# Both convolutions, five key decays and the sample copies moved from VectorE to GpSimd in an eight-core decoder layer

**Profiler page.** One profiled execution on the slowest core, in us unless ns is written; L12 is line 12 of the kernel. 1 busy time (PEld: TensorE's weight loads), 2 busy tenths in 40 slices (PEclk: granted clock), 3 DMA queues, 4 the chain that ended last, 5 costly groups with the idle time before them and its releaser, 6 DMA issues.

```text
span 757.4 us, 9612 instructions; the slowest of 8 cores (743.1 to 757.4 us)
## 1 busy us (share of the span) xinstructions
PE 716.8 (95%) x3654; PEld 488.3 (64%) x3654; DVE 592.3 (78%) x673; ACT 509.7 (67%) x580; POOL 24.2 (3%) x37
## 2 busy tenths in 40 slices
PE   4898999999989999999999999999998999999983
PEld 4766777776757776775756666777765655566541
DVE  5547675689699687988879887697877798999775
ACT  4486657675567855666697686677757776676663
POOL 3000000002000000001000000000000010000001
PEclk9999999999999999999999999999999999999997
DMA  8978999999999999999999999999999989999994
GB/s 231 266 206 190 234 234 282 299 321 272 257 299 301 262 294 281 302 294 315 336 319 317 279 318 296 305 296 306 309 289 327 333 301 312 296 315 335 322 316 161
DMA packets 61890, 218.30 MB, mean 288 GB/s; under 512 B 6997, under 2 KB 7253, under 8 KB 61834
## 3 DMA queue, kind: packets, MB, share of 16 engines
q1 hardware_dynamic: 60156, 213.54, 93.3%
q0 software_dynamic: 1296, 3.47, 1.6%
q10 hardware_dynamic: 392, 0.67, 0.4%
HBM read 214.68 MB, written 2.98 MB: 287 GB/s over the span
## 4 chain that ended last, share of the span: by engine, by line
PE 64%; DMA 17%; DVE 8%; ACT 5%; issue 3%; SPq 2%; ACTq 0%; DVEq 0%
PE bank L676 44%; DMA raw<-w_all 14%; PE bank L617 8%; PE bank L700 4%; DVE low L1307 4%; DMA raw<-w_q_k 3%; ACT high L879 3%; SPq L419 2%; PE bank L582 2%; ACT junk L861 1%; PE bank L719 1%; PE bank L734 1%; PE bank L778 1%; PE bank L773 1%; DVE decay L1353 1%
## 5 line engine op out<-in xcount | busy, mean ns | idle before, releaser
L1307 DVE TENSOR_TENSOR low<-raw,high 128x1024 fp32r<-128x1024 f32 x392 | 466.6, 1223 | 123.0 <-ACT high L879 118.1
L879 ACT ACTIVATE high<-raw 128x1024 fp32r<-128x1024 f32 x392 | 407.3, 1059 | 185.7 <-DMA raw<-w_all 116.6
L676 PE MATMUL bank<-low,x_hi 128*72 128x512 f32 (+1 forms) x448 | 141.0, 396 | 6.8 <-DVE low L1307 5.9
L676 PE MATMUL bank<-high,x_hi 128*72 128x512 f32 (+1 forms) x448 | 140.9, 395 | 0.9 <-ACT high L879 0.8
L676 PE MATMUL bank<-high,x_lo 128*72 128x512 f32 (+1 forms) x448 | 139.7, 393 | 0.0
L676 PEld LDWEIGHTS bank<-low,x_hi 128*72 128x72 f32 (+1 forms) x448 | 61.7, 142 | 52.8 <-DVE low L1307 17.0
L676 PEld LDWEIGHTS bank<-high,x_lo 128*72 128x72 f32 (+1 forms) x448 | 63.5, 142 | 40.1
L676 PEld LDWEIGHTS bank<-high,x_hi 128*72 128x72 f32 (+1 forms) x448 | 61.9, 142 | 37.6 <-ACT high L879 3.5
L617 PE MATMUL bank<-all_hi,high 128*128 128x260 f32 x256 | 53.9, 293 | 5.2 <-ACT high L879 5.2
L617 PE MATMUL bank<-all_lo,high 128*128 128x260 f32 x256 | 53.2, 291 | 0.0
L617 PEld LDWEIGHTS bank<-all_hi,high 128*128 128x128 f32 x256 | 42.4, 197 | 8.0 <-ACT high L879 6.4
(11 more groups left out here) (252 smaller groups left out, 713.7 us busy)
## 6 DMA issues: line engine op xcount, KB each, us to landing
raw<-w_all SPq DMA_DIRECT2D x352, 512.0 KB, 10.9
raw<-w_q_k SPq DMA_DIRECT2D x32, 512.0 KB, 10.4
h_rows<-x_rows SPq DMA_DIRECT2D x4, 1024.0 KB, 14.6
raw<-x_ah SPq DMA_DIRECT2D x8, 512.0 KB, 11.2
state<-s POOLq DMA_DIRECT2D x4, 512.0 KB, 11.6
state_s<-state SPq DMA_DIRECT2D x4, 512.0 KB, 14.9
final_g<-final_g SPq DMA_DIRECT2D x2, 288.0 KB
own_rows<-x_rows SPq DMA_DIRECT2D x2, 256.0 KB, 5.7
```

The costliest lines, as they stand in the source:

```text
L676: mm = MM(bank[0:rows, 2 * PAIR[name] + n, :], lhs, (hi, lo)[wp][:, n * HW:(n + 1) * HW], start=(k == 0 and a == 0), stop=(k == KT - 1 and ...
L879: A(high[s % HIS][:, :], raw[slot][:, :], ACT.Copy).then_inc(hi_ready, 1)
L1307: V.tensor_tensor(low[slot][:, :], raw[slot][:, :], high[s % HIS][:, :].bitcast(F32), ALU.subtract).then_inc(lo_ready, 1)
```

**Timings so far.**

| what | before |
| --- | --- |
| median of 3 runs (lowest, highest) | 762.03 us (758.63, 762.75) |
| the profiled execution: its time, span of its slowest core | 759.2 us, 757.4 us |
| spans of the 8 cores | 743.1 to 757.4 us |
| TensorE busy | 716.8 us, 95% of the span |
| VectorE busy | 592.3 us, 78% |
| ScalarE busy | 509.7 us, 67% |
| GpSimd busy | 24.2 us, 3% |
| HBM traffic over the span | 287 GB/s |
| chain of waits: TensorE, DMA, VectorE, ScalarE | 64%, 17%, 8%, 5% |
| `low` subtractions on VectorE | 392, mean 1.223 us |
| convolution on VectorE | 10 operations, 7.7 us in all, at 275.4 to 279.4 and 297.3 to 301.3 us |
| decays of the other rows' keys, L1379 | 8 operations, mean 0.619 us, the first five at 318.0 to 320.8 us |
| sample copies, L1511 | 8 operations, 1.2 us in all, at 498.1 to 499.3 us |
| `x_lo<-x_g,x_hi` of 128x296 on VectorE, L1238 | 4 operations: shortest 0.456, longest 0.922 us |
| `u_row` written (L1447), first and second half | ends at about 171 and 225 us |
| first use of conv (`z_t`, L1486), of the decayed keys by TensorE (L734) | 302.6 us, 364.9 us |

**Reference program.**

```python
h = rmsnorm(x, norm_g)
ga, gb, cB, cC, cx, cg, q, k, v, gg, lr = split(h @ w_in)          # 512 prompt rows + 8 sequences of 8 sample rows, D = 2048
u = cC * cx
conv = sum(u_pad[:, j:j + L] * conv_w[j] for j in range(3))        # depthwise, width 3
branch_a = (cB * conv * silu(cg)) @ w_branch_a
log_a = log_sigmoid(lr @ w_alpha2 + b_alpha) / 16
# gated linear attention: S_t = diag(alpha_t) S_{t-1} + k_t^T v_t, o_t = q_t S_t
branch_b = (rmsnorm(o) * silu(gg)) @ w_branch_b
x = x + (sigmoid(ga) * branch_a + sigmoid(gb) * branch_b) @ w_out
y = rmsnorm(x)
```

**Patch.** GpSimd gets, in its own program order, `convolve(0)` and `convolve(1)` (each after its part of u_t is written and the two small stores of u are issued), then the decays of key blocks 0 to 4, and, after the loads of two states, the eight sample copies. The same operations leave VectorE, which keeps the decays of key blocks 5 to 7, all of them now at under(15). `make_z` gets a wait on `conv_ready`.

```diff
@@ -48,6 +48,7 @@
 UNIT = 2 * W
 HALF = W * 4
 HIS = 5
+POOL_KEYS = 5
 NSLOT = 8
 
 
@@ -311,7 +312,7 @@
         res_in, fin_in = [sem(f"res_in{n}") for n in range(2)], [sem(f"fin_in{n}") for n in range(2)]
         y_sum, y_sq, y_mean, y_root, y_weighted, y_rstd, y_done, y_out = (
             sem(n) for n in ("y_sum", "y_sq", "y_mean", "y_root", "y_weighted", "y_rstd", "y_done", "y_out"))
-        dve_self, act_self = sem("dve_self"), sem("act_self")
+        dve_self, act_self, pool_self = sem("dve_self"), sem("act_self"), sem("pool_self")
 
         def pair_of(name, rows):
             return bank[0:rows, 2 * PAIR[name]:2 * PAIR[name] + 2, :].rearrange("p b c -> p (b c)")
@@ -362,8 +363,8 @@
         AT_SOFT, AT_LOGS, AT_OWN = (under(5), under(5) + 4, under(6), under(6) + 4), (under(7), under(7) + 5), under(8)
         AT_SUMS = (under(9),) * 3 + (under(9) + 4,) + (under(10),) * 3 + (under(10) + 4,)
         AT_QROWS, AT_Q = END["q"] + 4, POS["k", 5] + 1
-        AT_EXPS, AT_CONV = (under(10) + 6, under(10) + 8), (under(12), under(13))
-        AT_OTHERS = (under(14),) * 5 + (under(15),) * 3
+        AT_EXPS = under(10) + 6, under(10) + 8
+        AT_OTHERS = {j: under(15) for j in range(POOL_KEYS, NJ)}
         AT_CX = [cover(END[f"cx{half}"] + 4) for half in range(2)]
         AT_U, AT_SIG = ([cover(END[f"{name}0"] + 4), END[f"{name}1"] + 4] for name in ("cc", "cg"))
         AT_P = [END[f"cb{half}"] + 4 for half in range(2)]
@@ -432,6 +433,31 @@
 
         @block.gpsimd
         def _(pool):
+            count = [0]
+
+            def link(ins):
+
+                count[0] += 1
+                ins.then_inc(pool_self, 1)
+                pool.wait_ge(pool_self, count[0])
+
+            def convolve(half):
+
+                pool.wait_ge(u_states, 1)
+                pool.wait_ge(u_saved, half + 1)
+                k0 = half * KT // 2
+                ks = slice(k0, k0 + KT // 2)
+                w = vecs[:, V_CW:V_CW + 3 * KT].rearrange("p (k j) -> p k j", j=3)
+
+                def tap(j):
+                    return u_t[:, ks, j:j + NX], w[:, ks, j:j + 1].to_broadcast([P, KT // 2, NX])
+
+                link(nc.gpsimd.tensor_tensor(conv[:, ks, :], *tap(0), ALU.mult))
+                for j in (1, 2):
+                    link(nc.gpsimd.tensor_tensor(conv_tmp[:, :, :], *tap(j), ALU.mult))
+                    link(nc.gpsimd.tensor_tensor(conv[:, ks, :], conv[:, ks, :], conv_tmp[:, :, :], ALU.add))
+                pool.sem_inc(conv_ready, 1)
+
             pool.dma_start(vecs[:, :], vecs_d).then_inc(vecs_in, 16)
 
             for half in range(2):
@@ -456,6 +482,12 @@
                 pool.wait_ge(u_ready, half + 1)
                 pool.dma_start(conv_p_d[:, c], u_row[OWN - 2:OWN, :]).then_inc(conv_out, 16)
                 pool.dma_start(conv_s_d[:, c], u_row[NR - 2:NR, :]).then_inc(conv_out, 16)
+                convolve(half)
+
+            for j in range(POOL_KEYS):
+                pool.wait_ge(k_saved, j + 1)
+                pool.wait_ge(e_ready, 1 + j // (NJ // 2))
+                nc.gpsimd.tensor_tensor(oth_k[:, j, :], oth_k[:, j, :], decay_of(j), ALU.mult).then_inc(kd_ready, 1)
 
             pool.wait_ge(piece_done, END["k"] + 1)
             pool.dma_start(first[:, :], first_d).then_inc(first_in, 16)
@@ -469,6 +501,11 @@
 
             load_state(2)
             load_state(3)
+            pool.wait_ge(ah_high, 1)
+            for dst, frm in ((ah_hi, x_hi), (ah_lo, x_lo)):
+                for h in range(H):
+                    ins = nc.gpsimd.tensor_copy(dst[:, :, h, OWN:NR], frm[:, :, OWN:NR].bitcast(F32))
+            ins.then_inc(ah_smp, 1)
             pool.wait_ge(piece_done, END["ah"] + 1)
             load_state(0)
             load_state(1)
@@ -1461,24 +1498,9 @@
                 dve.wait_ge(p_ready, half + 1)
                 dve.sem_inc(freed(f"cb{half}")[0], 1)
 
-            def convolve(half):
-                dve.wait_ge(u_saved, half + 1)
-                dve.wait_ge(u_states, 1)
-                k0 = half * KT // 2
-                ks = slice(k0, k0 + KT // 2)
-                w = vecs[:, V_CW:V_CW + 3 * KT].rearrange("p (k j) -> p k j", j=3)
-
-                def tap(j):
-                    return u_t[:, ks, j:j + NX], w[:, ks, j:j + 1].to_broadcast([P, KT // 2, NX])
-
-                link(V.tensor_tensor(conv[:, ks, :], *tap(0), ALU.mult))
-                for j in (1, 2):
-                    link(V.tensor_tensor(conv_tmp[:, :, :], *tap(j), ALU.mult))
-                    link(V.tensor_tensor(conv[:, ks, :], conv[:, ks, :], conv_tmp[:, :, :], ALU.add))
-                dve.sem_inc(conv_ready, 1)
-
             def make_z(half):
                 dve.wait_ge(p_turned, half + 1)
+                dve.wait_ge(conv_ready, half + 1)
                 for b in range(2):
                     k0 = half * KT // 2 + 4 * b
                     ks = slice(k0, k0 + 4)
@@ -1502,14 +1524,6 @@
                         ins = V.scalar_tensor_tensor(out=ah_lo[:, d, :, dst], in0=src[:, :, c], scalar=g,
                                                      in1=ah_hi[:, d, :, dst].bitcast(F32), op0=ALU.mult, op1=ALU.subtract)
                     ins.then_inc(ah_low, 1)
-
-            def ah_samples():
-
-                dve.wait_ge(ah_high, 1)
-                for dst, src in ((ah_hi, x_hi), (ah_lo, x_lo)):
-                    for h in range(H):
-                        ins = V.tensor_copy(dst[:, :, h, OWN:NR], src[:, :, OWN:NR].bitcast(F32))
-                ins.then_inc(ah_smp, 1)
 
             def update_state(h):
                 dve.wait_ge(upd_mm, h + 1)
@@ -1621,7 +1635,7 @@
                         other_sums(j)
                 if s == AT_OWN + 4:
                     decay_queries()
-                for j in range(NJ):
+                for j in range(POOL_KEYS, NJ):
                     if s == AT_OTHERS[j]:
                         decay_others(j)
                 if s == AT_KEYS:
@@ -1652,8 +1666,6 @@
                         silu(f"cg{half}", sig_row[0:NR, :], half + 1, T_ROW2)
                     if s == AT_P[half]:
                         make_p(half)
-                    if s == AT_CONV[half]:
-                        convolve(half)
                     if s == AT_P[half] + 7:
                         make_z(half)
                     if s == END[f"gg{half}"] + 5:
@@ -1667,8 +1679,6 @@
                 for i in range(NAH):
                     if s == AT_AH[i]:
                         ah_lows(i)
-                if s == AT_AH[1] + 2:
-                    ah_samples()
                 for h in range(H):
                     if s == head_times(h) + 12:
                         update_state(h)
```

**Effect.** Change in run time: +0.66%.

The kernel with the change takes 765.78 us (median of 20 runs, 762.5 to 775.9) against 761.53 us of 20 runs of the kernel before: a ratio of 1.0066 with a 95% interval of 1.0048 to 1.0084. It is slower, by about 5 us. In some executions the cores of one die have a lower clock and the time is longer: the medians cover all runs, the ratio only the undisturbed ones, and so it lies above the quotient of the two medians (1.0056).

A forecast was written before the change was run, and what follows sets the result against it. The prediction took TensorE to bind where the moved work stood, with the weight stream close behind. From 762.0 us it subtracted 0.5 gained and added 0.5 lost, giving 762 us, between 757 and 767.

The forecast's parts named there:

- VectorE's relief is worth about 0.5 us: Where the moved work stood: 12.0 us leaves VectorE, TensorE's idle time there is 1.6 us, so 0.5 us gained.
- the results are ready long before they are read: GpSimd starts soon after 190 and 230 us, results are wanted at 302 and 365 us, so no reader waits.
- GpSimd's own time: Moved work on GpSimd: 7 us per convolution, about 5 for five decays, 2 to 3 for copies, 21 us in all.
- The slowing of VectorE: Beside 21 us of GpSimd work, VectorE's work would lengthen by 5 to 9 us.
- 3 to 7 us less: VectorE's net relief after its slowing beside GpSimd, some 3 to 7 us, nearly all in idle time.
- the price of the second convolution: Where the second convolution and decays would fall, VectorE was busy 21.6 of 24 us: 0.5 us lost.
- the unlikely way to the other side: From 230 to 245 us slowed `low` fall 5 us behind TensorE, DMA cannot catch up: 767 us; slower by over 0.5%, chance 0.20.

**Why the prediction was wrong.**

The forecast was no change, 762 us, and the measured outcome is slower by 0.66% (interval 0.48 to 0.84%; medians of all runs 765.78 and 761.53 us). The value lay inside the range of 757 to 767, which says little, as that range held a loss of 5 us as well as none; that the change costs was missed.

The main cause: GpSimd's tensor_tensor operations hold up VectorE's subtractions and scans that read two tensors from SBUF, and the second convolution runs in a stretch where VectorE was already busy for 21.6 of 24 us. Four `low` took 8.7 us there instead of 4.6, TensorE waited for them for 3 us on the slowest core between 244 and 251 us, and its clock was then granted at 0.57 for 4 us, which cost another 1.6 us (the clock fell on four of the eight cores). Counted from the first half of `u_row`, TensorE began the key piece behind this stretch 4.9 us later than before on the mean of the cores (81.9 against 77.0 us), 0.9 us of it from the first convolution, and still was 4.6 us behind 83 us later, at the last key piece. With all VectorE work left in its old place and the GpSimd operations merely added, the kernel was slower by 0.57% (interval 0.25 to 0.88%) with the same waits (4.4 us between 186 and 262 us, 4.2 with the change, 0.8 before). With memsets instead, 7.1 us of them in place of each convolution and 5.0 us in place of the decays, which read nothing, no VectorE operation was longer and TensorE waited 0.0 us in one profile and 0.7 us in another.

The Trainium skill, "SBUF — State Buffer", section "Who interferes with whom", says that a VectorE instruction with two SBUF inputs contends with a GpSimd instruction that reads SBUF and not with one that only writes it; this case's traces agree on both halves, with `low` at 2.18 us beside GpSimd's products and 1.16 us (four in 4.63) beside its memsets.

Point by point:

- That TensorE and the weight stream bind where the work was taken away, so that VectorE's relief is worth about 0.5 us: right. With the convolutions and five decays computed nowhere the ratio was 0.9997 (0.9962 to 1.0032), so nothing was gained that can be measured.
- That the results are ready long before they are read: right. No reader waited; the convolutions were done at 248 us and first read at 305.
- GpSimd's own time, forecast 21 us from a rate of 2.3 ns a column: it was 29.4 us (convolutions 17.2, decays 9.8, copies 2.4). The first convolution took 6.6 us, as the rate from a single product (2.3 ns a column) gave. The second took 10.6 and the decays 9.8 instead of 5, as they were themselves held up by VectorE. The estimate took a rate of GpSimd alone for work beside a busy VectorE.
- The slowing of VectorE, forecast 5 to 9 us, from one pair of operations at 10 us beside a cast (1.60 us instead of 0.92): it was 15.7 us, about half of GpSimd's 29.4. With 12.0 us taken away, VectorE ended up with more to do, not 3 to 7 us less. The pair itself gave more than was made of it: 0.68 us lost beside a cast of 0.90 us is 0.76, and 16 us over 21. Only with the cast before it counted in full (0.66 us more) does it come to 9, and 5 comes out of neither. The eight scans of 128x64, beside GpSimd operations of 1.2 to 1.5 us, took 0.97 us each instead of 0.28, the longest 1.56.
- The step that failed is the one after it, the price of the second convolution: "I count 0.5 us lost there". The term measured 4.0 us, and 4.9 with what the first convolution left. The forecast saw the stretch in which VectorE had 2.4 us of slack in 24, named the second convolution as falling into it, and gave the outcome (the `low` subtractions fall behind, the DMA cannot catch up, 767 us) as the unlikely way to the other side. Four microseconds more of `low` are more than the 2.4 us of slack in that stretch, and TensorE is what was left to wait. The runs show 2.6 us of waits there on the mean of the cores (0.2 before) and 5.3 us in the stretch from the second half of the convolution's input (`u_row`) to the first gated row (`m_row`), 338.4 against 333.1.
- A loss that the forecast left out, and that counted in part: beside the first convolution TensorE waited 2.4 us near 197 us on the slowest core, and on the mean of the cores was 2.1 us late right behind it. At the next key piece 0.9 us of this was left, and the cores reached the second half of `u_row` no later than before (51.7 us after the first half, 52.0 before). That the weight stream, which binds there too, made up for the rest is likely and not shown.

Which of the two parts did it: with the convolutions put back alone the ratio was 1.0010 (0.9982 to 1.0038) and TensorE's wait 0.5 us. With the decays put back alone the wait was 4.5 and 5.0 us in two profiles, though the times scattered too much to give a usable ratio. So the convolutions; that they alone cost the full 5 us is shown by the traces (the last key piece began 165.8 us after the first `u_row`, with the whole change 165.0, before 160.4) and not by the time. How far the cost depends on the operations being in a row stays open: drawn some 6 us apart they still left 2.7 us of waits, the last key piece began at 163.4 us, and the ratio measured there (interval 0.9856 to 1.0104) decides nothing. A small cost of GpSimd's memsets (ratio 1.0041 and 1.0018, intervals 1.0003 to 1.0079 and 0.9975 to 1.0062) is not excluded either; no trace shows where it would be.

**What to carry to other kernels.**

Work moved to GpSimd need not relieve VectorE when both read SBUF and VectorE's operations have two SBUF inputs: here 12.0 us taken off cost 15.7 us of slowing. Before moving it, look at VectorE's idle time where the work will run, not where it was, and as a first estimate, from this one kernel (15.7 of 29.4 us), add half of GpSimd's time to VectorE there. If it has to be GpSimd, try its reads beside VectorE work that has an input in PSUM, or where VectorE idles; only a few such operations were seen here, and they were not slowed.

**What the runs showed of the hardware that was not expected.**

- The contention goes both ways and differs with what stands beside it: a product of 592 columns on GpSimd took 1.20 us with VectorE idle, 1.20 us beside VectorE's short scans, which took three times their length, and 2.06 beside `low`, and `low` 2.0 to 2.2 us instead of 1.16. With the same GpSimd operations drawn apart, ten `low` ran on undisturbed (11.43 us) while one GpSimd addition waited inside its own record for 11.81 us. Both are the same pair of operations; what decides which engine gives way was not found out. The Trainium skill, "SBUF — State Buffer", section "Who interferes with whom", says of the ports that VectorE and GpSimd share that they are an exclusive lock. It adds that issue order, not the operation's shape, decides who blocks. The 11.81 us agree with a lock: the addition ended 1.3 us after the last of the ten `low`, nearly its whole length of 1.45. The 8.72 us of four `low` agree roughly: undisturbed, they take 4.63 us, and the GpSimd operations beside them about 5.1 (an estimate from 1.19 to 1.45 us for each in the kernel with the operations drawn apart), in sum 9.7, so that about 1 us of it went side by side. Which of the two issued first was not looked at.
- The wait does not show as idle time of either engine: it lies inside the recorded length of the operations, and what brings it out is a comparison of mean lengths (1.243 against 1.223 us for `low`, 0.971 against 0.284 for the 128x64 scans).
- VectorE operations with an input in PSUM were not longer beside GpSimd's copies: four operations `ah_lo<-bank,vecs,ah_hi` (128x256 and 128x128, PSUM and SBUF) took 1.39 us while GpSimd made the copies, and the four behind them, with GpSimd idle, 1.38. That is four operations only.
- A wait of TensorE of 2.49 us was followed by 4 us at a mean granted clock of 0.57, so mostly at 1.2 GHz and not 2.4, with matmul pairs 0.85 us apart instead of 0.46. It does not always follow: behind the second convolution it did on four of the eight cores, and on two others a wait of 2.46 and 2.50 us was followed by 4 us at 1.00. What sets the two apart was not found out.
